# At most three expert rows in flight instead of up to twelve, in a decoder layer with a product-key expert FFN

**Trace summary.** One profiled execution on the slowest core, in us unless ns is written; L12 is line 12 of the kernel. 1 busy time (PEld: TensorE's weight loads), 2 busy tenths in 40 slices (PEclk: granted clock), 3 DMA queues, 4 the chain that ended last, 5 costly groups with the idle time before them and its releaser, 6 DMA issues.

```text
span 238.0 us, 4532 instructions; the slowest of 8 cores (235.6 to 238.0 us)
## 1 busy us (share of the span) xinstructions
PE 155.0 (65%) x1866; PEld 107.8 (45%) x1866; DVE 144.9 (61%) x351; ACT 56.2 (24%) x108; POOL 77.6 (33%) x67
## 2 busy tenths in 40 slices
PE   0579899599999996978595710366342333334994
PEld 0369899599789875746474500011010000001231
DVE  3635799998579644333039489888655545543751
ACT  3290615419720322350002110311000001000100
POOL 2059522552710000000314760158834504850000
PEclk9999999979999999799959765555555555555589
DMA  7999999999999999999998999999999999999981
GB/s 183 276 325 333 336 326 348 340 348 344 344 340 341 340 317 322 335 328 333 329 346 307 291 303 341 355 333 351 336 343 351 330 341 348 339 339 348 292 289 26
DMA packets 11740, 76.17 MB, mean 320 GB/s; under 512 B 1792, under 2 KB 1952, under 8 KB 3016
## 3 DMA queue, kind: packets, MB, share of 16 engines
q1 hardware_dynamic: 6632, 42.32, 53.5%
q0 software_dynamic: 5088, 33.56, 41.8%
HBM read 75.74 MB, written 0.13 MB: 319 GB/s over the span
## 4 chain that ended last, share of the span: by engine, by line
DMA 39%; PE 35%; DVE 16%; issue 5%; ACT 3%; SPq 1%; DVEq 0%; ACTq 0%
DMA ring<-in_experts,vm 24%; DMA ring<-in_weights 15%; PE kv L888 10%; PE kv L890 5%; PE kv L936 4%; PE own L936 4%; PE misc L1128 4%; DVE mkbuf L570 3%; PE kv L1122 2%; DVE wlo L488 2%; DVE ring L850 2%; ACT whi L399 1%; PE misc L982 1%; DVE vm L840 1%; PE misc L1029 1%
## 5 line engine op out<-in xcount | busy, mean ns | idle before, releaser
L1122 PE MATMUL kv<-ring,vm 128*32 128x256 f32 x256 | 33.5, 608 | 53.2 <-DVE vm L840 53.2
L850 DVE SCALAR_TENSOR_TENSOR ring<-ring,xT 128x1024 f32<-128x1024 f32 x32 | 39.1, 1223 | 21.9 <-DMA ring<-in_experts,vm 21.6
L355 POOL DMA_INDIRECT ring<-in_experts,vm x29 | 33.6, 1160 | 37.4 <-PE kv L1122 25.2
L1122 PEld LDWEIGHTS kv<-ring,vm 128*32 128x32 f32 x256 | 7.5, 137 | 80.0 <-issue 79.7
L305 POOL TENSOR_TENSOR wlo<-ring,whi 128x704 fp32r<-128x704 f32 x8 | 16.4, 2048 | 29.3 <-ACT whi L378 16.6
L476 ACT ACTIVATE vm<-vm 128x1 f32<-128x1 f32 x32 | 6.5, 203 | 73.3 <-DVE ring L850 73.3
L936 PE MATMUL own<-ring,hbuf 128*32 128x128 f32 x512 | 18.0, 297 | 4.3 <-issue 4.2
L488 DVE TENSOR_TENSOR wlo<-ring,whi 128x1344 fp32r<-128x1344 f32 x8 | 16.5, 2062 | 5.9 <-ACT whi L378 3.6
L341 POOL TENSOR_TENSOR xT<-hbuf,rb 128x256 f32<-128x256 f32 x4 | 2.8, 727 | 50.6 <-DVEq L745 50.6
L936 PEld LDWEIGHTS own<-ring,hbuf 128*32 128x32 f32 x512 | 15.6, 119 | 5.8 <-issue 5.5
L840 DVE TENSOR_SCALAR vm<-con,vm 128x32 f32<-128x32 f32 x32 | 12.5, 392 | 8.7 <-ACT vm L476 8.7
(11 more groups left out here) (227 smaller groups left out, 259.0 us busy)
## 6 DMA issues: line engine op xcount, KB each, us to landing
ring<-in_weights SPq DMA_DIRECT2D x38, 1024.0 KB, 20.5
xT<-in_xT SPq DMA_DIRECT2D x2, 512.0 KB, 5.2
mkbuf<-in_keysT SPq DMA_DIRECT2D x1, 1024.0 KB, 21.8
ring<-in_experts,vm POOLq DMA_INDIRECT x38, 25.7
out<-nat SPq DMA_DIRECT2D x2, 64.0 KB, 2.0
angles<-in_angles SPq DMA_DIRECT2D x2, 32.0 KB, 19.0
con<-in_con SPq DMA_DIRECT2D x1, 56.0 KB, 18.8
vec<-in_vec SPq DMA_DIRECT2D x1, 39.0 KB, 3.5
```

What stands on the lines that cost most here:

```text
L355: P.indirect_dma_start(gring[:, slot, :], None, a["experts"], bass.IndirectOffsetOnAxis(ap=expert[:, grp, k:k + 1], axis=0)).then_inc(S("r ...
L850: V.scalar_tensor_tensor(out=down, in0=down, scalar=1.0, in1=xrep, op0=ALU.mult, op1=ALU.mult, accum_out=dots[:, i:i + 1]).then_inc(S("dot ...
L1122: last = mm(acc[OWN * j:OWN * j + OWN, :], spread[:, i % SPREADS, :], gring[:, slot, at:at + COLS], start=False, stop=i == GATHERS - 1)
```

**Starting point.**

- time, median of 3: 239.82 us
- profiled execution: its time, its span on the slowest core: 239.89 us, 238.0 us
- spans of the 8 cores: 235.6 to 238.0 us
- DMA, whole span: 76.17 MB, mean 320 GB/s
- of this the gathers' queue: 33.56 MB
- the chain that ended last, by engine: DMA 39%, PE 35%, DVE 16%, issue 5%
- TensorE granted clock, mean on the slowest core: 0.778

**Computes.**

```python
def peer_ffn(h, w_query, keys_1, keys_2, w_down, w_up):
    ...
    sc, ci = lax.top_k(cand, PEER_TOPK)
    ...
    expert = e1 * PEER_N_KEYS + e2
    g = jax.nn.softmax(sc, axis=-1).astype(h.dtype)

    def one_chunk(args):
        xc, ec, gc = args
        u = w_down[ec]
        a = jax.nn.gelu(jnp.einsum('cd,chkd->chk', xc, u), approximate=False)
        vv = w_up[ec]
        return jnp.einsum('chk,chkd->cd', gc * a, vv)
    ...
```

**Change tried.** Row i (3 to 28) is issued only when row i-3 has added all 16 to its semaphore, besides the waits that were there. The `down` pieces of rows 29, 30 and 31 wait for rows 25, 26 and 27; the `up` and `col` pieces follow without a wait of their own. The order of the issues, the bytes and all other engines' programs stay as they were.

```diff
+AHEAD = 3
...
+            def landed(i):
+
+                pool.wait_ge(S("row%d" % ((i + EXPERT_SLOT0) % GRING)), 16 * (i // GRING + 1))
+
...
                 if i >= GRING:
                     pool.wait_ge(S("up_done"), i - GRING + 1)
+                if i < LAST and i >= AHEAD:
+                    landed(i - AHEAD)
                 if i < LAST:
                     P.indirect_dma_start(gring[:, slot, :], None, a["experts"],
...
             for col, (name, i, at, n) in enumerate(PIECES):
+                if name == "down":
+                    landed(i - AHEAD - 1)
                 P.indirect_dma_start(gring[:, (i + EXPERT_SLOT0) % GRING, at:at + n], None, a["experts"].rearrange("n (b d) -> (n b) d", d=n),
```

**Predicted.** The prediction took the core as bound by its DMA engines, 1.00 busy at 342 GB/s. From 239.8 us it subtracted 0.9 for row 27 landing sooner and added 0.2 for small gaps: 239.1 us, range 237.6 to 241.6.

**Outcome.** Run time went up by 0.72%.

The kernel with the change took 242.03 us (median of 11 runs), the kernel before 240.36 us (median of 11 runs beside it): a ratio of 1.0072, 95% interval 1.0048 to 1.0096. One of the 11 runs with the change was in a slower state with a lower clock on one half of the chip; all ratios here compare fast runs alone and are not simply the quotients of the medians. The kernel is 0.7% slower where 0.3% faster was forecast, and its time lies above the forecast range. A part of that excess is the base: the kernel before measured 240.36 us beside it, and 239.82 in the three runs that the forecast started from. The profiled execution took 242.03 us, its slowest core 240.2 us (235.8 to 240.2 over the cores).

What follows compares the result with a forecast made beforehand.

Steps and rivals of the forecast that it cites:

- the engines should mostly stay fed: Row gathers: when a row lands, two remain behind it, 6.1 us of transfer, against 0.94 to 1.99 us per GpSimd issue.
- 0.2 us for small gaps: Row gathers: 0.2 us added back to 238.9 us for small gaps in the DMA engines' work, giving 239.1 us.
- 6.1 us of two rows in the queue: Row gathers: transfer time of the two rows left when one of three lands, one row taking 3.07 us.
- The leaders are held back: DMA engines running ahead: a three-row window limits about 0.62 MB, 1.8 us, moved out of turn before row 27 lands.
- half of 1.8 us: Row 27's landing: half the out-of-turn transfer time is regained, so it lands 0.9 us sooner and the fixed chain follows.
- If the engines share one memory limit, the laggards gain: Row gathers: holding leading DMA engines back would help engines still owing row 27, if all share one memory limit.
- The tail: Seven pieces issued after row 27: about 10 us of issues ending near 229.5 us, landing near 232, just before needed.
- The other side: Row gathers: engines drift and run dry some 0.1 us per row over 25 rows, giving 242 us; slower had chance 0.35.

**Why the prediction was wrong.**

- **The main cause.** With three rows out the gathers run at a lower rate. With only the whole rows held to three in flight and the last pieces free, the kernel took 241.41 us against 239.68 (ratio 1.0060, 1.0036 to 1.0085); with the wait of the last pieces alone it took 239.66, no difference. With up to six whole rows out the loss is gone (1.0006), with two it is 7.7%. In the changed kernel the eight cores gather at a mean 331.2 GB/s from 150 to 210 us, and at 339.9 before.
- **The step that failed: "the engines should mostly stay fed", with 0.2 us for small gaps.** The DMA engines did stay busy, 98.7% of their time for 98.8%, but the forecast took a busy engine for one at full rate. The term was too small about twelvefold: 339.9 / 331.2 is 2.6% more time, and over the 93.2 us from the first issue to row 27 that is 2.4 us. The forecast set 6.1 us of two rows in the queue against 0.94 to 1.99 us for an issue, and had no number for the time from a landing to the issue that hangs on it. In the changed kernel the issue ends 2.0 us after the landing. That time counts: with unused work on GpSimd that makes the issue begin 0.7 us later and end 0.3 us later, the loss went from 0.6% to 2.0% and the rate from 329.4 to 320.5 GB/s (whether that work's own writes to on-chip memory cost a part of this wasn't separated).
- **The page that bears on it.** The Trainium skill, "DMA: Bandwidth & Descriptors", section "Anatomy of one DMA — SWDGE (gpsimd) path", gives a DMA from GpSimd a fixed part of about 2.0 us beside its bytes. By its formula one row of 1.05 MB is an estimated 4.4 us. No run here shows such a part by itself, since a row nearly always has others ahead of it: on the slowest core no row landed less than 7.9 us after its issue began with three out, and none less than 5.9 us with two.
- **"The leaders are held back" was right in bytes, and brought no time.** The forecast was that engines that run ahead move less out of turn, and that half of 1.8 us comes back so. When a row landed, 0.64 MB of later rows had been moved before, and 0.29 MB with the change. The 0.35 MB are 1.0 us at 339.9 GB/s, and 0.9 was forecast. But the rate fell with it: 2.4 us lost, 1.0 gained, some 1.4 us net by this rough sum. Row 27 was to come 0.9 us sooner and comes 0.9 us later counted from the first issue (94.1 us for 93.2), 1.1 us later with the whole rows alone held to three.
- **"If the engines share one memory limit, the laggards gain" isn't seen.** One 8 KB transfer took a mean 381 ns before and 391 after, the reverse. With four rows out the engines were as far apart as before (0.67 MB moved ahead) at 336.1 GB/s, and with the issue held back they were as close as with three out (0.31 MB) and the loss tripled. So the distance between the engines alone doesn't set the rate; how many rows are out, and how soon the next is issued, does.
- **The tail was judged about rightly.** The seven late pieces were to land near 232 us, just in time. The slowest core of the changed kernel waited 0.84 us for a piece at the end, TensorE's end came 14.5 us after row 27 for 14.2 before, and the wait of the pieces alone cost nothing measurable.
- **The other side was named, and its number is in part luck.** The forecast's strongest counter-case was engines that run dry for 0.1 us per row over 25 rows, at 242 us. The time was 242.03 us, and 2.4 us over 28 rows is 0.09 us each. But 1.0 us of that was won back, and the base was 0.5 us above the forecast's, so the agreement to 0.03 us means nothing. And that the DMA engines run dry isn't shown at three rows out: their busy share hardly moved, and the transfers that would show a wait took no longer than the others.
- **What stays open.** Why transfers take longer with three rows out. If a DMA engine that is ahead ran out of rows, the first transfer of its next row should be the late one. By the trace's records of single transfers it took a mean 389 ns with the change and 382 before, the other transfers 390 and 381; only with the issue held back (430 and 400) and with two rows out (0.8 us or more) does it stand out. So the wait for the next row is shown for two rows out and in part for the delayed issue, and isn't shown to be the mechanism at three. Each rate, and each time to row 27, is from one profiled execution per kernel (those with four out and with the issue held back on another chip than the rest of the runs behind the change): with four rows out row 27 also came 94.1 us after the first issue, though the time was only 0.2% up, so differences of some tenths of a us there aren't safe. Of the difference between the two profiled executions, 0.7 us lies ahead of the first issue, and the kernel with only the whole rows held to three had none of it (126.1 us for 126.2); I take that for scatter between executions.

**What to carry to other kernels.**

A limit on transfers in flight has a price even when the transfer engines look busy, and the time from a landing to the end of the next issue (2.0 us here) belongs in the sum. Here gathers of 1 MB lost rate with three out; four were nearly enough, six as good as twelve. Judge such a limit by the rate in the stretch, not by the busy share, and scan two or three settings, since the loss grows steeply (7.7% for two out, 0.6% for three; the 0.2% for four can't be told from none).

**What the runs showed that I hadn't expected.**

A DMA share of 98 to 99% doesn't mean that enough was in flight. It was 98.8% at 339.9 GB/s, 98.7% at 331.2 and 98.4% at 320.5; only at two rows out did it fall, to 84.5%.

Engines that are held together don't gather faster. With up to twelve rows out 0.64 MB of later rows had been moved, on the mean, when a row landed, much less than the queue allowed, and with six it was the same.
